# Other start addresses in SBUF for the activation tiles of a two-block transformer kernel

## The diff under test

Only start addresses and distances of tiles change; every instruction has the operands, sizes and waits that it had.

- AS, the distance of the k tiles of ahi and alo, goes from 320 words (1280 bytes) to 288 (1152 bytes). act_at, where ahi starts, goes from 128 past a multiple of 256 bytes to a multiple of 256. So all 16 k tiles started at 128 past such a multiple, and now even ones start at 0 and odd ones at 128. The small tiles lam, qkgain, ynsum and xstat are placed behind alo for this.
- R2, the start of the region, goes from 128 past a multiple of 256 to a multiple of 256; what lies there moves along, yhi and ylo among it. ghi and glo stay at 128, since their region gets a base of R2 + 128.
- The first four gated heads of block 2 (z2hi_first, z2lo_first) lie T2 = 272 words apart instead of AS, and start at 0, 64, 128 and 192 past a multiple of 256 (before: all at 128). z0hi and z0lo go from 128 to 64.
- cv and p2 get places of their own in the region instead of those of tmp and of tiles that are free by then.
- raw, whi and wlo stay where they are, at 192 past a multiple of 256 (65,536 + 192 bytes before act_at in the old order).

```diff
-AS = 320
+AS = (T2 + 31) // 32 * 32
@@
-        lam = sb("lam", [P, 8])
-        subg = lam[:, 4:5]
-        eps = lam[:, 5:6]
-        qkgain = sb("qkgain", [P, 24])
-        ynsum = sb("ynsum", [P, 2, 4])
-        xstat = sb("xstat", [P, 4, 2])
-        act_at = place_at[0]
-        assert act_at % 256 == 128
+        place_at[0] = act_at = (place_at[0] + 255) // 256 * 256
         ahi = sb("ahi", [P, KD * AS], F32R)
         alo = sb("alo", [P, KD * AS], F32R)
...
+        lam = sb("lam", [P, 8])
+        subg = lam[:, 4:5]
+        eps = lam[:, 5:6]
+        qkgain = sb("qkgain", [P, 24])
...
+        ynsum = sb("ynsum", [P, 2, 4])
+        xstat = sb("xstat", [P, 4, 2])
...
-        R2 = place_at[0] + (128 - place_at[0]) % 256
+        R2 = (place_at[0] + 255) // 256 * 256
@@
-        ghi, glo, pr = region(("ghi", [P, FT, TB], F32R), ("glo", [P, FT, TB], F32R), ("pr", [P, 2, TB], F32))
-        cv = sb("cv", [P, 4, TB], F32, at_=tmp_at)
+        ghi, glo, cv, pr = region(("ghi", [P, FT, TB], F32R), ("glo", [P, FT, TB], F32R), ("cv", [P, 4, TB], F32),
+                                  ("pr", [P, 2, TB], F32), base=R2 + 128)
         FIRST_GATED = 4
-        qk2, v2, gs2, cos, sin, turn, sq2, rs2, n2, nc2, pT2, nm2, sum2, vt2, _, z2hi_first, z2lo_first = region(
+        qk2, v2, gs2, cos, sin, turn, sq2, rs2, n2, nc2, p2, pT2, nm2, sum2, vt2, z2hi_first, z2lo_first = region(
...
-            ("n2", [P, 2, T2], F32), ("nc2", [P, 2, T2], F32), ("pT2", [P, 2, 3, T2], F32),
+            ("n2", [P, 2, T2], F32), ("nc2", [P, 2, T2], F32), ("p2", [P, 2, 3, T2], F32), ("pT2", [P, 2, 3, T2], F32),
...
-            ("z2_pad", [P, 32], F32), ("z2hi_first", [P, FIRST_GATED, AS], F32R), ("z2lo_first", [P, FIRST_GATED, AS], F32R))
-
-        p2 = sb("p2", [P, 2, 3, T2], F32, at_=R2 + 4 * (24 * T2 + 3 * 1024 + KD * T2))
+            ("z2hi_first", [P, FIRST_GATED, T2], F32R), ("z2lo_first", [P, FIRST_GATED, T2], F32R))
@@
-        z0_at = R2 + 4 * (16 * T2 + 3 * D + KD * TB + 2 * P + T2) + 192
+        z0_at = R2 + 4 * (16 * T2 + 3 * D + KD * TB + 2 * P + T2)
@@
-                return (z2hi_first, z2lo_first)[part][:, h, 0:T2]
+                return (z2hi_first, z2lo_first)[part][:, h, :]
```

## The program it belongs to

```python
# block 1: three attention mixers with gates, then a convolutional feed-forward net
y = rmsnorm(x, pre_mix_g)
qkv_a, qkv_b, qkv_c, gates = split(y @ w_in)            # 2048 -> 9,984 columns
ya, yb, yc = diff_attention(..), sliding_window_attention(..), moba_attention(..)
mix = ga * (ya @ w_oa) + gb * (yb @ w_ob) + gc * (yc @ w_oc)
x = x + rmsnorm(mix @ w_out, post_mix_g)
h = rmsnorm(x, pre_ffn_g)
x = x + rmsnorm(conv_ffn(h, w_up, conv_w, conv_b, w_down), post_ffn_g)   # 2048 -> 11,264 -> 2048
# block 2: 16 meta tokens are put ahead (272 tokens); attention layer, then gated linear attention
h = concatenate([meta, x])
h = h + rmsnorm(attention_mixer(rmsnorm(h), ..), ..)     # 16 heads, rotary, gate
h = h + rmsnorm(gla_mixer(rmsnorm(h), ..), ..)           # 4 heads, two directions
return h[:, 16:]
```

## Where the time went without the edit

| | |
|---|---|
| time, median of 3 (us) | 2397.12 (2396.34 to 2400.47) |
| profiled execution: time, span (us) | 2396.34, 2394.5 |
| TensorE matmul busy | 97% of the span |
| TensorE weight load busy | 90% |
| VectorE / ScalarE / GpSimd busy | 59% / 49% / 10% |
| DMA traffic | 402.37 MB, mean 168 GB/s |
| granted TensorE clock, mean | 0.989 of full speed |

### One profiled run, no edit

One profiled execution on the slowest core, in us unless ns is written; L12 is line 12 of the kernel. 1 busy time (PEld: TensorE's weight loads), 2 busy tenths in 40 slices (PEclk: granted clock), 3 DMA queues, 4 the chain that ended last, 5 costly groups with the idle time before them and its releaser, 6 DMA issues.

```text
span 2394.5 us, 43574 instructions
## 1 busy us (share of the span) xinstructions
PE 2318.3 (97%) x17033; PEld 2151.5 (90%) x17033; DVE 1410.9 (59%) x1814; ACT 1172.4 (49%) x1739; POOL 247.7 (10%) x202
## 2 busy tenths in 40 slices
PE   8999999998989999999999989999999899999898
PEld 7897899998879999999988879998889899998876
DVE  5555644457566666666655567885554454565544
ACT  5454544455455455545444454444545453665343
POOL 0000000015001222122100001220002000011210
PEclk9999999999999999999999989999999999999999
DMA  8544466646646665666666545443335555553343
GB/s 288 162 139 135 134 205 193 193 158 206 201 131 204 193 191 182 205 194 190 210 193 191 192 137 166 152 151 116 98 104 185 159 176 161 159 150 106 106 167 141
DMA packets 254406, 402.37 MB, mean 168 GB/s; under 512 B 15135, under 2 KB 111388, under 8 KB 253244
## 3 DMA queue, kind: packets, MB, share of 16 engines
q1 hardware_dynamic: 252452, 393.53, 53.3%
q10 hardware_dynamic: 1832, 7.13, 0.9%
HBM read 396.38 MB, written 4.22 MB: 167 GB/s over the span
## 4 chain that ended last, share of the span: by engine, by line
PE 91%; DVE 4%; ACT 3%; issue 1%; DMA 0%; POOL 0%; ACTq 0%; DVEq 0%; POOLq 0%; SPq 0%
PE bank L1761 61%; PE bank L1858 13%; PE bank L2284 4%; PE bank L1776 2%; DVE wlo L1135 2%; ACT whi L573 1%; PE bank L2250 1%; PE bank L2075 1%; PE bank L2044 1%; PE bank L1801 1%; PE bank L2211 1%; PE bank L2013 0%; PE bank L2019 0%; PE bank L1923 0%; PE bank L2203 0%
## 5 line engine op out<-in xcount | busy, mean ns | idle before, releaser
L1135 DVE TENSOR_TENSOR wlo<-raw,whi 128x1024 fp32r<-128x1024 f32 x749 | 953.6, 1283 | 784.9 <-ACT whi L573 781.5
L1761 PE MATMUL bank<-ahi,whi 128*128 128x256 f32 (+1 forms) x4224 | 1201.8, 285 | 3.1 <-ACT gg L895 1.0
L1761 PE MATMUL bank<-alo,whi 128*128 128x256 f32 (+1 forms) x4224 | 1183.3, 280 | 0.0
L1761 PE MATMUL bank<-ahi,wlo 128*128 128x256 f32 (+1 forms) x4224 | 1183.0, 280 | 0.0
L573 ACT ACTIVATE whi<-raw 128x1024 fp32r<-128x1024 f32 x749 | 787.4, 1057 | 752.5 <-PE bank L1761 521.2
L1761 PEld LDWEIGHTS bank<-ahi,whi 128*128 128x128 f32 x4224 | 796.9, 189 | 20.3 <-issue 17.2
L1761 PEld LDWEIGHTS bank<-alo,whi 128*128 128x128 f32 x4224 | 796.6, 189 | 1.4 <-issue 0.2
L1761 PEld LDWEIGHTS bank<-ahi,wlo 128*128 128x128 f32 x4224 | 796.4, 189 | 0.0
L1858 PE MATMUL bank<-wlo,ghi 128*128 128x512 f32 x352 | 138.7, 394 | 0.0
L1858 PE MATMUL bank<-whi,glo 128*128 128x512 f32 x352 | 138.0, 392 | 0.0
L1858 PE MATMUL bank<-whi,ghi 128*128 128x512 f32 x352 | 136.6, 388 | 0.0
(11 more groups left out here) (305 smaller groups left out, 2300.9 us busy)
## 6 DMA issues: line engine op xcount, KB each, us to landing
raw<-in_w_up SPq DMA_DIRECT2D x176, 512.0 KB, 4.3
raw<-in_w_in SPq DMA_DIRECT2D x156, 512.0 KB, 4.0
raw<-in_attn_w_in SPq DMA_DIRECT2D x96, 512.0 KB, 3.9
raw<-in_gla_w_in SPq DMA_DIRECT2D x96, 512.0 KB, 3.8
raw<-in_w_down SPq DMA_DIRECT2D x80, 512.0 KB, 4.2
raw<-in_w_out SPq DMA_DIRECT2D x32, 512.0 KB, 4.4
raw<-in_attn_w_out SPq DMA_DIRECT2D x32, 512.0 KB, 3.7
raw<-in_gla_w_out SPq DMA_DIRECT2D x32, 512.0 KB, 3.7
```

The lines of the kernel that those rows point to most:

```text
L1135: dve.tensor_tensor(wlo[:, u % RING, :], raw[:, u % RAW, :], whi[:, u % RING, :].bitcast(F32), ALU.subtract).then_inc(wlo_ready, 1)
L1761: mm = pe.matmul(bank[:, base + t, 0:T], w[wp][:, k, col:col + P], rhs(ap, k0 + k), start=begins and k == 0 and (wp, ap) == (0, 0), stop=e ...
```

## Forecast, written ahead of the run

The prediction took TensorE to bound the kernel, through the pace at which matmuls stream operands. 7,056 x 2.2 ns = 15.5 us, stationary tiles nothing: 2397 + 16 = 2413 us, range 2393 to 2448.

## Measured

Slower: a run takes 1.4% more time than it did.

The changed kernel takes 2430.85 us (median of 4, 2430.48 to 2431.09) against 2396.73 us (median of 4): ratio 1.0143, 95% interval 1.013 to 1.0155, so 34 us slower. The direction was forecast, the size was not: 16 us were, in a range (2393 to 2448 us) wide enough to hold the result.

The account below looks back on a forecast made before the run.

Parts of the forecast that it names:

- the price: Charge for matmuls whose moving tile gets another start: 7,056 x 2.2 ns = 15.5 us.
- TensorE bounds the kernel there, and only the pace of its matmuls can move the end: Matmul stretches of lines 1761 and 1858: back to back without idle time, so only the pace of streaming operands counts.
- Moving tiles that get another start lose 2.2 ns each: Matmuls with moving ahi, alo, yhi, ylo, z2hi_first or z2lo_first: 2.2 ns likely, about half of some 4 ns.
- the worst case of the estimate: Moved tiles: some 4 ns a matmul, the spread of losses already seen, 10% less 6% of 107 ns.
- Tiles that stay lose nothing: Matmuls on tiles whose start stays: no charge; only the 7,056 with another start were counted.
- Stationary activation tiles cost nothing: L2284 and L1858 with ahi or alo: priced at nothing, since 512 columns leave the 188 ns weight load longer to hide.
- The way to no change: L2044 reads qk heads at four different starts, all 390 to 403 ns, so starts don't matter: 2397 us; same 0.27.
- The way to a faster kernel: Moved tiles at multiples of 256 stream without the 6.6 ns loss: 7,056 x 6.6 would give 2350 us; faster 0.13.

## Afterwards

### Why the prediction had the direction right and the size wrong

**Main cause.** A weight load is issued beside every matmul, and in every stretch of 96 matmuls or more without a break the pace depends on where the activation tile starts relative to the weight tile, modulo 256 bytes. Before, the difference was 192 throughout, and a 256-column matmul took 113.3 ns in the longest stretch. The change made it 64 for every other k tile, and the mean there went to 116.7 ns at an unchanged clock. It is the relative start and neither one alone: with all activations moved by 128 bytes the kernel took 2452.1 us, with the weights alone moved by 128 bytes 2451.0 us, and with both moved 2398.6 us, against 2398.4 us for the kernel before on the same chip. Nor is it the chance of one execution: more than 30 timed ones at a difference of 192 all took 2393.2 to 2401.8 us, and the longest stretch alone at the other pace would have added 18 us (486.19 against 467.87).

The step that failed is the price. The prediction charged 2.2 ns to each of 7,056 matmuls whose moving tile gets another start, 15.5 us, and nothing to any other; the paces add up to some 42 us (matmul busy time grew by 39.3).

- **TensorE bounds the kernel there, and only the pace of its matmuls can move the end.** Right. Matmul busy time grew by 39.3 us and the span by 36.3 us, at equal instruction counts and clock, while VectorE and ScalarE stayed where they were.
- **Moving tiles that get another start lose 2.2 ns each.** Too small. The estimate took about half of the spread, some 4 ns, between the losses of 256- and 272-column matmuls; but both forms had the same relative start, so that spread came with the length and said nothing of a start. In the longest stretch the matmuls on the moved (even) k tiles lost 4.4 ns on average (117.7 against 113.3), a little more than the worst case of the estimate.
- **Tiles that stay lose nothing.** The prediction gave no reason for this, and it was wrong; it missed about as much as the price did. Of the 8,640 matmuls of 256 columns on ahi or alo half moved, and at the paces of the longest stretch the 2.2 ns that each of these lost beyond the estimate come to 9.5 us, while the other half lost 2.3 ns each, 9.9 us, where nothing was counted. The odd k tiles, whose starts did not change relative to a multiple of 256, went from 113.3 to 115.6 ns there: the first matmul on such a tile runs at 116.8 ns and only the third at 114.2 ns, so the pace recovers over three matmuls and is lost again at the next even tile. Over the 8,640 the mean loss was some 3.5 ns, 30 of the 42 us.
- **Stationary activation tiles cost nothing.** Wrong in kind, small in size: 512-column matmuls with ahi or alo stationary went from 229.0 to 232.2 ns, some 3 us for 864 of them. When ghi and glo, the stationary tiles that the change leaves in place, were moved by 128 bytes with all other activations, their matmuls went from 228.9 to 233.3 ns.
- **The way to no change: starts do not matter, since matmuls on heads that start at four different places all take 390 to 403 ns.** Those are plain fp32 matmuls, of 272 columns at 392 ns, against 286 ns for fp32r with the same number of columns; they still take 392 ns after the change. The row was true and said nothing of the fp32r stream.
- **The way to a faster kernel: multiples of 256 stream without loss.** They do not by themselves. With every activation tile at a multiple of 256 the longest stretch ran at 113.3 ns a matmul, as before, when the weights were moved along (2398.6 us), and at 117.8 ns when they were not (2452.1 us).

That the change slows the kernel was forecast, but not for the reason that the runs show: the prediction looked at the start of the moving tile by itself. With the weights 128 bytes further on, moving all activations by 128 bytes makes the kernel faster, from 2451.0 to 2398.6 us. So the sign hung on where the weights lay, which the prediction did not weigh, and to that extent the direction was luck.

The row that should have raised the estimate stood in the profile before: a weight load lasts 188 ns and the next matmul starts 113 ns after the last, so two reads of SBUF run side by side all the time, and a change of starts may change how they meet. The Trainium skill, page "SBUF — State Buffer", section "Who interferes with whom", lists two read ports for TensorE, one for the moving operand and one for LDWEIGHTS, and calls them independent. In the long stretches of this case the pace of the two together goes from 113.3 ns to 117.8 ns when their relative start alone is changed, so here they are not independent in time; the measurement decides.

What stays open: how the two reads meet inside the memory was not seen. The relative start is also not all that counts: after a break in the stream, series of at most 72 matmuls ran at the other of the two paces (some 6% of the 256-column matmuls at a difference of 192, some 2% at 64), and the two layouts in which differences of 64 and 192 alternate each have stretches at 116.7 and at 117.8 ns. What picks the pace of a stretch at its beginning no run shows. Steps finer than 64 bytes were not tried, and the differences of 0 and 128 were reached by moving the weights alone.

### What to carry to other kernels

Where fp32r matmuls run back to back with a new weight load for each, treat the start of the moving tiles relative to the stationary ones as a tuning parameter: keep one relative start for all k tiles (their distance a multiple of 256 bytes, not merely packed) and try the few offsets by padding the weight ring (here four, 64 bytes apart, and 2 to 3% of the whole time lay between the best and the others). Price a change of layout on the whole stream and not on the moved tiles alone, because the tiles next to a badly placed one are slowed too. Whoever moves a weight buffer by 64 or 128 bytes, for whatever reason, has to look at the pace of the matmuls again, and at long stretches: a short one after a break can run at another pace with the same starts.

### What the runs showed of the hardware that was not expected

For 256 moving columns of fp32r at 2.4 GHz, with weights of 128 columns loaded beside each matmul, the pace in long stretches was 113.3 ns at a difference of 192 bytes (activation start less weight start, modulo 256), 117.8 at 64, 118.7 at 128 and 120.0 at 0. For 512 moving columns of weights with activations stationary the order was another: 226.7 ns at 0, 228.9 at 192, 232.4 at 128 (244.01/1050) and 233.3 at 64 (245.01/1050), so no one difference is best for both forms. The pace did not depend on whether VectorE or ScalarE were busy at the time (with all activations at 0, 117.8 ns in the longest stretch whether one, both or neither was). With the same starts a short series after a break in the stream can hold another pace: 117.8 ns for 72 matmuls at 192, 113.3 ns for 72 at 64.
